# A hybrid decoder block on eight cores: B loaded through GpSimd's queue, the S5 constants begun with the second tile of x

## The diff under test

ScalarE no longer issues the four loads of B; GpSimd issues them behind those of C, ahead of its second iota. VectorE takes four chain steps after each of tiles 1 to 4 (before: tiles 3 to 6) and one after each later tile. ScalarE does the Exp of dt behind tile 0 (before: 2), the Exp and Sin of the powers behind tile 4 (before: 6), and the Sin of CS behind tile 8 (before: 14).

```diff
@@ phase_ab, act
             e.dma_start(out=DPR, in_=D_skip.rearrange("(g p) -> g p", p=16)).then_inc(lam_in.sem, 16)
-            for g2 in range(2):
-                for BN, Bd in ((BNr, B_re), (BNi, B_im)):
-                    e.dma_start(out=BN[64 * g2:64 * g2 + 64, :, :], in_=bass.AP(Bd.tensor, g2 * 1024, [[16, 64], [2048, 16], [1, 16]])).then_inc(b_in.sem, 16)
             stats(0)
             stats(1)
...
-                if tt == 2:
+                if tt == 0:
                     e.wait_ge(par_ok.sem, par_ok.at("ev"))
                     e.activation(out=DTt, in_=LDT, func=AF.Exp).then_inc(ac.sem, ac.up("dt"))
...
-                if tt == 6:
+                if tt == 4:
                     e.wait_ge(ch.sem, ch.at("ph"))
                     e.activation(out=EXK, in_=EXK, func=AF.Exp).then_inc(ac.sem, ac.up())
...
-                if tt == 14:
+                if tt == 8:
                     e.wait_ge(ch.sem, ch.at("rot"))
                     e.activation(out=CS, in_=CS, func=AF.Sin, scale=TWO_PI_DOWN).then_inc(ac.sem, ac.up("rot"))
@@ phase_ab, dve
-                for _ in range(0 if tt < 3 else 4 if tt < 7 else 1):
+                for _ in range(0 if tt < 1 else 4 if tt < 5 else 1):
                     next(steps, None)
@@ phase_ab, pool
                     e.dma_start(out=CN2[ri][:, :, 64 * g2:64 * g2 + 64], in_=bass.AP(Cd.tensor, g2 * 1024, [[64, 16], [2048, 16], [1, 64]])).then_inc(c_in.sem, 16)
+            for g2 in range(2):
+                for BN, Bd in ((BNr, B_re), (BNi, B_im)):
+                    e.dma_start(out=BN[64 * g2:64 * g2 + 64, :, :], in_=bass.AP(Bd.tensor, g2 * 1024, [[16, 64], [2048, 16], [1, 16]])).then_inc(b_in.sem, 16)
             e.iota(IOKI, pattern=[[1, 128]], base=0, channel_multiplier=0).then_inc(io_done.sem, io_done.up("iotak"))
```

## What the kernel has to compute

```python
h = _rms(x, norm1_g)
proj = h @ w_in                       # u is the first 512 columns
u, q, k, v, qi, ki, wi, gates = split(proj)
# S5 branch: 32 groups of 16 channels, 64 complex states each
dt = exp(log_dt)[:, None]
mag = exp(A_re * dt)
abar_r, abar_i = mag * cos(A_im * dt), mag * sin(A_im * dt)
den = A_re**2 + A_im**2
nr = abar_r - 1.0
coef_r = (nr * A_re + abar_i * A_im) / den
coef_i = (abar_i * A_re - nr * A_im) / den
b = coef * (B @ u)                    # complex
s = scan(s[t] = abar * s[t-1] + b[t])
y = Re(C @ s) + D_skip * u
```

## The kernel as it stood

| what | value |
|---|---|
| median of 3 runs (lowest to highest) | 1817.25 us (1815.28 to 1817.32) |
| the profiled execution's own time | 1815.76 us |
| its span on the slowest core (core 5) | 1814.0 us |
| spans of the eight cores | 1807.7 to 1814.0 us |
| PE busy | 1166.1 us, 64% of the span |
| DVE busy | 950.0 us, 52% |
| ACT busy | 800.8 us, 44% |
| POOL busy | 358.0 us, 20% |

### Its profile

The page is one execution under the profiler, slowest core; times in us unless marked ns, Lnnn a source line. Parts: engine busy times, 40 slices in busy tenths (PEclk is TensorE's granted clock), DMA queues, the critical chain, the costliest instruction groups (busy, mean ns, idle before and its releaser), DMA issues. The chain is left out here.

```text
span 1814.0 us, 20324 instructions; the slowest of 8 cores (1807.7 to 1814.0 us)
## 1 busy us (share of the span) xinstructions
PE 1166.1 (64%) x5515; PEld 474.8 (26%) x5515; DVE 950.0 (52%) x1434; ACT 800.8 (44%) x1214; POOL 358.0 (20%) x1056
## 2 busy tenths in 40 slices
PE   2523558622100174556564559998859999999999
PEld 1213224300000010111110114443424444444444
DVE  2887836677998977867664433333522111111111
ACT  3622135568787597879786632222421110011100
POOL 0001020024453544536454300001000000000000
PEclk9766568855555587767766869999979999999999
DMA  7261420000000000000007022004995947335023
GB/s 160 70 93 21 72 72 1 1 0 7 6 1 0 1 1 7 6 7 7 13 7 121 20 45 43 0 1 108 265 198 86 134 66 155 105 47 70 1 70 94
DMA packets 90489, 98.97 MB, mean 55 GB/s; under 512 B 31796, under 2 KB 69720, under 8 KB 90360
## 3 DMA queue, kind: packets, MB, share of 16 engines
q0 software_dynamic: 42384, 41.69, 16.4%
q1 hardware_dynamic: 43680, 55.69, 11.3%
q10 hardware_dynamic: 4312, 0.28, 0.2%
HBM read 116.85 MB, written 21.10 MB: 76 GB/s over the span
## 5 line engine op out<-in xcount | busy, mean ns | idle before, releaser
L1241 DVE TENSOR_SCALAR_CACHE_REDUCE arena<-arena 128x1664 uint8<-128x1664 f32 (+6 forms) x224 | 315.9, 1410 | 109.4 <-POOL arena L1196 81.5
L1125 ACT ACTIVATE arena<-arena 128x1792 int8<-128x1792 f32 (+6 forms) x224 | 304.4, 1360 | 94.4 <-POOL arena L1196 87.2
L1193 POOL TENSOR_SCALAR arena<-arena 128x1 int32<-128x1 f32 x434 | 176.6, 414 | 262.0 <-DVE arena L1241 130.1
L1067 PE MATMUL psall<-arena 64*128 64x512 bf16 (+3 forms) x76 | 39.8, 524 | 268.6 <-ACT arena L1110 267.6
L1579 DVE TENSOR_TENSOR arena<-arena,psall 128x512 bf16<-128x512 f32 x88 | 60.5, 687 | 262.0 <-ACT arena L1569 262.0
L1569 ACT ACTIVATE arena<-psall 128x512 f32<-128x512 f32 x88 | 52.5, 597 | 325.5 <-PE psall L1550 325.5
L1548 PE MATMUL psall<-arena 128*128 128x512 bf16 x704 | 168.0, 382 | 12.2 <-PEq L1501 12.2
L1550 PE MATMUL psall<-arena 128*128 128x512 bf16 x704 | 167.2, 381 | 0.0
L1097 PE MATMUL psall<-arena 128*128 128x512 bf16 x136 | 63.4, 466 | 152.2 <-ACT arena L1132 131.9
L1561 PE MATMUL psall<-arena 128*128 128x512 bf16 x704 | 154.0, 382 | 4.0 <-DVE arena L1579 4.0
L1132 ACT ACTIVATE arena<-psall 128x1024 bf16<-128x1024 f32 x136 | 138.2, 1022 | 14.3 <-PE psall L1089 13.8
(11 more groups left out here) (254 smaller groups left out, 1841.9 us busy)
## 6 DMA issues: line engine op xcount, KB each, us to landing
arena<-x SPq DMA_DIRECT2D x32, 512.0 KB, 10.5
arena<-w_ffn_gate POOLq DMA_DIRECT2D x10, 1024.0 KB, 12.2
arena<-w_ffn_up POOLq DMA_DIRECT2D x10, 1024.0 KB, 18.1
x_scratch<-arena SPq DMA_DIRECT2D x16, 512.0 KB, 14.6
arena<-x_scratch SPq DMA_DIRECT2D x32, 256.0 KB, 3.9
y<-arena SPq DMA_DIRECT2D x32, 256.0 KB, 2.6
arena<-w_ffn_down POOLq DMA_DIRECT2D x2, 2816.0 KB, 30.8
arena<-w_in POOLq DMA_DIRECT2D x4, 1024.0 KB, 15.7
```

The lines of the kernel that those rows point to most:

```text
L1125: e.activation(out=junk_a[ca.n % 2][:, 0:width(qt)], in_=isc[qt], func=AF.Sign, bias=bias, accum_out=cnt[b][:, 1:2]).then_inc(ca.sem, ca.u ...
L1193: e.tensor_scalar(out=drop[b][:, g:g + 1], in0=cnt[b][:, g:g + 1], scalar1=off[g], scalar2=DNF[b][:, g, j:j + 1], op0=ALU.is_lt, op1=ALU.m ...
L1241: e.tensor_scalar(out=junk_d[:, 0:width(qt)], in0=isc[qt], scalar1=thr, scalar2=None, op0=ALU.is_ge, op1=ALU.add, accum_out=cnt[b][:, 0:1] ...
```

## A guess before measuring

The prediction took VectorE's first-phase work, ending at 155.1 us, as the bound, with only its idle time able to go: 11.7 + 8.7 - 8, about 12 us, giving 1805 us, range 1796 to 1814.

## Timing with the edit

Run time went down by 0.67%.

The changed kernel takes 1804.47 us (median of 4 runs, 1803.74 to 1805.03) against 1816.51 us before (median of 4): a ratio of 0.9933, 95% interval 0.9921 to 0.9945, some 12 us less. Ratios are taken from undisturbed runs alone, medians from all runs, so in the experiments the two can differ by a microsecond or two.

The account below looks back on a forecast made before the run.

Parts of the forecast that it names:

- The early start, 11.7 us: Start of first phase: without the B loads ScalarE starts by about 7 us, VectorE's first normalization near 12, gaining 11.7 us.
- the route to the other side: GpSimd's queue blocks on B's small pieces, VectorE starts no earlier, new idle time at second group: about 1823 us; slower 0.07.
- B needed only when the chain is 20 steps on: VectorE's chain in the first phase: B is not needed before 20 steps of it; no size given.
- The idle 8.7 us at the first group of projections: VectorE's 8.70 us idle ahead of 48.66, behind the first u projections: large chain steps would take most of it.
- The charge of 8 us: First phase: VectorE's idle time returning at the second group of projections and at the Sin of the rotation, 8 us together.
- the fifth of the 16 table steps: VectorE's tables in the first phase: this step starts near 91 us instead of 103.22, then tables run without waits as before.
- That later phases only shift: After the first phase: every later phase starts behind VectorE's S5 tables, so only the end of VectorE's first-phase work counts.

## Looking back

### Why the prediction was right, and where its sum was not

The cause first: the kernel is some 12 us faster (ratio 0.9933) mainly because ScalarE is no longer held by its own issue of the four B loads, until 20.97 us on the core that was read, so that VectorE, whose work ends the first phase, begins its first normalization about 12 us earlier. With only B moved the kernel was about 8 us faster (0.9956), 5.6 us of it in the first phase; with only the new order of the chain and of ScalarE's functions it was at most slightly faster (0.9993, interval 0.9983 to 1.0004).

The forecast added two idle stretches of VectorE that would go, 11.7 and 8.7 us, and took off 8 us that would come back: about 12 us, all of it in the first phase.

**The early start, 11.7 us: right.** The first normalization starts 11.6 us earlier on the core that was read and 12.1 us in the mean of the cores. GpSimd issued the four loads in 0.88 us each and began its second iota at 8.17 us, so the route to the other side, that its queue would block as ScalarE's had, did not come about. The forecast had B needed only when the chain is 20 steps on; the kernel needs it in the 17th, which starts at 52.6 us, and VectorE does not wait there: B had landed near 32 us.

**The idle 8.7 us at the first group of projections: right in kind.** It shrank to 2.4 us. But this was not additional to the early start: with B moved alone the wait there grew to 10.7 us, so the chain's steps mostly kept the early start from being lost there. That is why the new order, worth little by itself, is worth about 4 us of the first phase on top of the early start (end at 150.2 us with B moved alone, 146.1 with both), and 1.4 us without it.

**The charge of 8 us for what comes back at the second group of projections and at the Sin of CS: too small, the step that failed.** On the core that was read the second group took 8.70 us of VectorE's time and the Sin of CS 3.30, together 12.0, and the Sin of the powers, which I had left out, another 3.18: 15.2 us in place of 8. Two waits became shorter that the sum did not have, by 2.4 us at the third group and 0.9 us around the Exp of dt. So the waits for ScalarE give 11.7 + 6.3 - 15.2 + 2.4 + 0.9, about 6.1 us on this core, where the forecast had 12.

A wait that the sum did not have is TensorE's for C, which lands 6 us later; the first group of projections ends near 41 us behind it. When the later tiles of x were held back until C was in, that wait was gone, so it is the earlier loads of x that make C late; by what way was not tested. With B issued only after C the wait stayed at 5.1 us of 5.7, so B has little part in it. What C's lateness costs stays open: holding x back gained nothing (0.9942), because ScalarE then waited for x.

**The end of the first phase: 12 us forecast, 9.7 measured** (155.8 to 146.1 us in the mean of the cores, 8 on the core that was read). Of these 8, the idle time behind ScalarE gives 6.1: 27.0 us in five waits before, 17.7 in five and 3.2 in one after. Another 1.7 is one normalization that took 2.94 us before, while GpSimd copied a table, and takes 1.28 like the others in the changed kernel, where the copy falls in an idle stretch. In the mean of the cores the same two terms are 7.5 and 1.7 us, 9.2 of the 9.7. The forecast read the end off the fifth of the 16 table steps, near 91 us instead of 103.22. It started at 93.38, and the two places are not alike: before, all normalizations stood ahead of that step, in the changed kernel one (97.60 us) still stands behind it, so that of 9.8 us at the step 7.9 are left at the end.

**That later phases only shift: wrong, by 2 us in the kernel's favour.** In the last stage all eight cores gain 1.9 to 2.0 us. ScalarE's list is four loads shorter; the last Silu of the second half is not 0.28 us late any more, TensorE's gap before the last projection is 1.90 us instead of 2.18, and its granted clock stays at the higher level behind it. With four other small loads put in B's place on ScalarE's list, the late Silu and the longer gap returned on all eight cores, and the half clock and the 2 us on seven; on the eighth, where the clock stayed up, the longer gap cost 0.3 us. So the number of loads ahead on ScalarE's list decides it. What makes the Silu late is not shown: wherever it was late, a load of instructions started 0.6 to 0.9 us behind its start. The Trainium skill ("Runtime: NRT & Kernel Launch", section "Instruction fetch mechanics") says that an engine's instructions are refilled in blocks while it runs and that the cost of a block's end is mostly hidden. If the late Silu is such an end, the traces agree that the cost is small, 0.28 us, but here it was not hidden. About 1.3 us more appear between the first phase and attention; they were not isolated.

So 1805 us against 1804.47 is closer than the sum deserves, and in part luck: the first phase gave 2.3 us less than forecast, the rest of the kernel 2 to 3 us more.

One follow-up was measured: with the Sin of CS back behind tile 14 both waits that it caused went, and the first phase ended another 3.8 us earlier (142.3 us); the whole kernel came to 0.9919, which the intervals do not tell apart from 0.9933.

### What to carry to other kernels

Look for the issue rows of a computing engine's queue ahead of its first instruction: where it is held there, as ScalarE was here by loads of many small pieces (4312 packets with 0.28 MB on its queue), try another engine's queue, and price the move by when the other inputs are in. That the small pieces are what held it was not tested apart from the queue. When work is moved into an idle stretch, follow the list on to the next stretch of the same kind, since the idle time may only have moved, and ask whether an earlier start brings the loads into each other's way.

### What the runs showed of the hardware that was not expected

- ScalarE was held 11.7 us and 3.0 us by the issue of two of B's loads (64 KB each; 0.7 and 1.7 us by the other two), GpSimd took 0.88 us for each of the same four.
- Four issues more or less at the head of ScalarE's list decided, more than a millisecond later, whether one activation in a critical chain started 0.28 us late, and so cost or saved 2 us there. A packet of the queue "instruction" follows each such late row by 0.6 to 0.9 us; on-time rows have such packets behind them too.
- TensorE's granted clock fell to the lower of its two levels (1.2 GHz) behind an idle gap of 2.18 to 2.20 us on 23 of 24 cores (three kernels) and behind one of 1.90 us in the same place on none of 40 (five kernels), with TensorE busy throughout ahead of both. The fall cost 1.7 us, the longer gap alone 0.3.
- A normalization on VectorE and a copy on GpSimd that overlapped held each other up: in the kernel before GpSimd's copy started first on all eight cores, by 0.02 to 0.03 us, and the normalization took 2.94 us instead of 1.28. With only the new order the copy was first on three cores (normalization 2.35 to 2.55 us), and on four the normalization was (1.28 us), with the copy at 2.74 to 2.95 us instead of 1.89.
